# Differential attention inside a two-layer backbone: stacked split score products, a deeper tile pipeline, rotation and root on GpSimd

## What was changed

Scores: each float32 score product of 64 rows becomes two products of float32r operands with 128 rows. The key operand `kA[j]` holds the rounded keys in one half of the partitions and what the rounding left in the other half; `qH[j]` holds the rounded, already scaled queries in both halves, and `qL[j]` their remainder in one half and zeros in the other. ScalarE writes the rounded parts, VectorE the remainders.

Pipeline: the scores of tile n+1 are issued between the three transpose rounds of tile n-1, whose value product follows; output tiles are turned three tiles later, together with a later round. The weights `p0` have three buffers. The first exponential is no longer scaled by its sum: the mix uses the ratio of the two sums, and the normalisation at the end takes up the rest, with the epsilon multiplied by the squared sum. The maxima are written negated, and the exponential's scale is in the queries.

GpSimd: it rotates the keys (after the third tile) and the queries (after the sixth tile) of the next head in place, with a rotation table of a quarter of the width per sine or cosine. It also adds the epsilon, takes the power -0.5 and scales the output tile. ScalarE takes each tile's product, squares it and writes the turned output. The core of the diff follows; most lines that are taken away are shown above in the kernel and left out here.

```diff
     with ExitStack() as ctx:
...
+        tmp = sb("tmp", [P, NS, P])
+        rope = sb("rope", [P, 3, NS, DQK // 2])
+        kA = [sb(f"kA{j}", [P, NK * P], F32R) for j in range(2)]
+        qH = [sb(f"qH{j}", [P, T], F32R) for j in range(2)]
+        qL = [sb(f"qL{j}", [P, T], F32R) for j in range(2)]
         assert KEYS == T
...
+        p0 = [K.hT[:, 4], K.hT[:, 5], K.hT[:, 7]]
+        p1 = sb("p1", [P, 2, KEYS])
         aT = K.hT[:, 6]
...
+        o, raw, sq = sb("o", [P, 2, P]), sb("raw", [P, 2, P]), sb("sq", [P, P])
+        mx, sums = sb("negmax", [P, 2, 2]), sb("sums", [P, 2, 2])
...
         nlam = sb("nlam", [P, 1])
...
+        R = [0, 3 * PIECE]
         TR, AV = 6 * PIECE, 7 * PIECE
+        def half(j):
+            return slice(j * DQK, (j + 1) * DQK)
...
         def scores_ps(j, n_tiles):
...
+        LAG = 3
+        SESSIONS = 3 * NS + 1 + LAG - 1
+        def session(n, r):
+            return 3 * (n - 1) + r if n <= NT else 3 * NS + n - NT
+        def of_session(n, r):
+            p = rounds(keys_of(n - 1)[1])[r] if n <= NT else None
+            last = n > NT or r == len(rounds(keys_of(n - 1)[1])) - 1
+            return p, n - LAG if last and n >= LAG else None
+        def rotate(eng, which, h, t, sem, base):
+            src, off, come, per, roped = ((q, 0, s["q_in"], 16, s["q_roped"]), (k, 1, s["k_in"], 32, s["k_roped"]))[which]
+            turn = Steps(eng, sem)
+            turn.base = base
+            y = src[:, off:off + NS]
+            x = y.rearrange("p t (j a f) -> p t j a f", j=2, a=2)
+            tp = t.rearrange("p t (j a f) -> p t j a f", j=2, a=2)
+            wide = [rope[:, i].unsqueeze(2).to_broadcast([P, NS, n, DQK // 2]) for i, n in enumerate((4, 2, 2))]
+            eng.wait_ge(come, h * per + per)
+            turn.did(eng.tensor_tensor(tp[:, :, :, 0], x[:, :, :, 1], wide[1], ALU.mult))
+            turn.did(eng.tensor_tensor(tp[:, :, :, 1], x[:, :, :, 0], wide[2], ALU.mult))
+            turn.wait()
+            y4 = y.rearrange("p t (g f) -> p t g f", g=4)
+            turn.did(eng.tensor_tensor(y4, y4, wide[0], ALU.mult))
+            turn.wait()
+            eng.tensor_tensor(y, y, t, ALU.add).then_inc(roped, 1)
...
         with nc.Block() as block:
...
+                pool.dma_start(rope[:], d["rope"]).then_inc(s["rope_in"], 16)
+                load_k(0)
                 load_q(0)
...
                 load_v(0)
...
+                pool.memset(half_down[:], -0.5).then_inc(s["norm"], 1)
+                pool.wait_ge(s["rope_in"], 16)
+                rotate(pool, 1, 0, tmp[:], s["rope_pool"], 0)
+                def rescale(h, i):
+                    pool.wait_ge(s["squared"], h * NT + (i + 1))
+                    pool.wait_ge(s["tiny"], h * NT * 3 + 3 * i + 2)
+                    pool.sem_inc(s["order"], 1)
+                    b = slice(i % 2, i % 2 + 1)
+                    pool.tensor_tensor(norm[:, b], ss[:, b], en[:, i % 4:i % 4 + 1], ALU.add).then_inc(s["norm"], 1)
+                    pool.wait_ge(s["norm"], h * NT * 2 + 2 * i + 2)
+                    pool.tensor_tensor(rs[:, b], norm[:, b], half_down[:], ALU.pow).then_inc(s["norm"], 1)
+                    pool.wait_ge(s["norm"], h * NT * 2 + 2 * i + 3)
+                    if i >= 2:
+                        pool.wait_ge(s["turned"], h * SESSIONS + session(i - 2 + LAG, 2 if i - 2 + LAG < NT else 0) + 1)
+                    pool.sem_inc(s["order"], 1)
+                    pool.tensor_scalar(o[:, i % 2], raw[:, i % 2], rs[:, b], None, ALU.mult).then_inc(s["scaled"], 1)
+                def head(h, more):
+                    for i in range(NT):
+                        if more and i == 0:
+                            pool.wait_ge(s["k_turned"], h + 1)
+                            pool.sem_inc(s["order"], 1)
+                            load_k(h + 1)
+                            pool.wait_ge(s["q_turned"], h + 1)
+                            pool.sem_inc(s["order"], 1)
+                            load_q(h + 1)
+                        rescale(h, i)
+                        if more and i == 2:
+                            pool.wait_ge(s["k_roped"], h + 1)
+                            rotate(pool, 1, h + 1, tmp[:], s["rope_pool"], h * 6 + 3)
+                        if more and i == 5:
+                            pool.wait_ge(s["k_roped"], h + 2)
+                            rotate(pool, 0, h + 1, tmp[:], s["rope_pool"], h * 6 + 6)
+                    if more:
+                        pool.wait_ge(s["q_roped"], h + 2)
+                        pool.wait_ge(s["av"], (h + 1) * NT)
+                        pool.sem_inc(s["order"], 1)
+                        load_v(h + 1)
+                over_heads(pool, head)
...
                 def turn_k(h):
...
+                    pe.wait_ge(s["k_roped"], h + 1)
+                    pe.wait_ge(s["k_in"], h * 32 + 32)
                     for i in range(NK):
...
+                        mm = pe.transpose(K.ps[:, R[0] + i * P:R[0] + (i + 1) * P], k[:, i], K.c("ident"))
                     mm.then_inc(s["k_turned"], 1)
                 def turn_q(h):
...
+                    pe.wait_ge(s["q_roped"], h + 1)
                     for i in range(NT):
...
+                        mm = pe.transpose(K.ps[:, R[1] + i * P:R[1] + (i + 1) * P], q[:, i], K.c("ident"))
                     mm.then_inc(s["q_turned"], 1)
+                def score(h, i, j):
+                    k0, n = keys_of(i)
+                    if i == 0:
+                        pe.wait_ge(s["k_split"], h * 2 + 4)
+                        pe.wait_ge(s["q_split"], h * 2 + 2)
+                    else:
+                        pe.wait_ge(s["expd"], h * 2 * NT + (2 * (i - 1) + j + 1))
+                    for c, w in chunks(n):
+                        a = R[j] + c * PIECE
+                        for part in (qH, qL):
+                            mm = pe.matmul(K.ps[:, a:a + w], part[j][:, q_cols(i)], kA[j][:, k0 + c * CH:k0 + c * CH + w],
+                                           start=part is qH, stop=part is qL)
+                    mm.then_inc(s["scored"], 1)
+                def turn(h, n, r):
+                    if n <= NT and r >= len(rounds(keys_of(n - 1)[1])):
+                        return
+                    p, done = of_session(n, r)
+                    if p and r == 0:
+                        pe.wait_ge(s["mixed"], h * NT + n)
+                    if done is not None:
+                        pe.wait_ge(s["scaled"], h * NT + done + 1)
+                    pe.wait_ge(s["tr_free"], h * SESSIONS + session(n, r) + 1)
+                    at = TR
+                    if p:
+                        for y in range(p[0], p[0] + p[1]):
+                            mm = pe.transpose(K.ps[:, at:at + P], p0[(n - 1) % 3][:, y * P:(y + 1) * P], K.c("ident"))
+                            at += P
+                    if done is not None:
+                        mm = pe.transpose(K.ps[:, at:at + P], o[:, done % 2], K.c("ident"))
+                    mm.then_inc(s["turned"], 1)
+                def product(h, i):
+                    k0, n = keys_of(i)
+                    pe.wait_ge(s["tr_free"], h * SESSIONS + session(i + 1, len(rounds(n)) - 1) + 2)
+                    if i == 0:
+                        pe.wait_ge(s["v_in"], h * 32 + 32)
+                    pe.wait_ge(s["raw_out"], h * NT + i + 1)
+                    for y in range(n):
+                        mm = pe.matmul(K.ps[:, AV:AV + P], aT[:, y * P:(y + 1) * P], v[:, k0 // P + y], start=(y == 0), stop=(y == n - 1))
+                    mm.then_inc(s["av"], 1)
+                def between(h, more, n, j):
+                    if n < NT:
+                        score(h, n, j)
+                    elif more and n == NT:
+                        pe.wait_ge(s["expd"], h * 2 * NT + (2 * (NT - 1) + j + 1))
+                        if j == 0:
+                            turn_k(h + 1)
+                        else:
+                            turn_q(h + 1)
+                    elif more and n == NT + 2:
+                        score(h + 1, 0, j)
                 turn_k(0)
                 turn_q(0)
+                for j in range(2):
+                    score(0, 0, j)
                 def head(h, more):
...
+                    for n in range(NT + LAG):
+                        if n:
+                            turn(h, n, 0)
+                        between(h, more, n + 1, 0)
+                        if 0 < n <= NT:
+                            turn(h, n, 1)
+                        between(h, more, n + 1, 1)
+                        if 0 < n <= NT:
+                            turn(h, n, 2)
+                            product(h, n - 1)
                 over_heads(pe, head)
             @block.scalar
             def _(act):
...
+                act.sem_inc(s["tr_free"], 1)
+                act.sem_inc(s["raw_out"], 1)
...
+                def copy_k(h, j):
                     act.wait_ge(s["k_turned"], h + 1)
...
```

(137 more changed lines are left out.)

110 lines of the change are left out of this document (6 added, 104 removed).

## What the kernel has to compute

```python
def apply_rope(x, cos, sin):
    half = DQK_A // 2
    x1, x2 = x[..., :half], x[..., half:]
    return jnp.concatenate([x1 * c - x2 * s, x2 * c + x1 * s], axis=-1)   # latent q and k only

s = jnp.einsum('bqhjd,bkhjd->bhjqk', qblk, k) * DQK_A ** -0.5
p = jax.nn.softmax(s, axis=-1)
a = p[:, :, 0] - lam * p[:, :, 1]
o = jnp.einsum('bhqk,bkhe->bqhe', a, v)
o_a = rms_norm(o, g_attn) * (1.0 - lam_init)
```

## Where the time went without the edit

| what | value |
|---|---|
| time, median of 3 runs | 4802.41 us (4795.02 to 4803.56) |
| span of the profiled execution | 4797.8 us |
| busy over the span: PE, PEld, DVE, ACT, POOL | 83%, 71%, 28%, 23%, 5% |
| attention stage, first instruction to next stage's first | 642.46 to 1129.84 us |
| its first score product | 664.60 us |
| value product of one tile, 18 recorded passes, just after idle | 4.21 us |
| the same in the last full tile of the last head, from 1118.10 us | 2.28 us |
| ACT exponential of one 128x1152 part | 1.23 us |
| ACT table load, two per head | 1.28 us |
| ACT copy of all turned keys, of all turned queries | 1.21, 1.12 us |
| four transposes of a round at full clock (four records) | 0.66 us |
| DVE rotation of one of queries or keys, four operations | 1.23, 0.69, 0.69, 1.22 us |

### Profiler output for the unedited kernel

One profiled execution on the slowest core, in us unless ns is written; L12 is line 12 of the kernel. 1 busy time (PEld: TensorE's weight loads), 2 busy tenths in 40 slices (PEclk: granted clock), 3 DMA queues, 4 the chain that ended last, 5 costly groups with the idle time before them and its releaser, 6 DMA issues. The chain is left out here.

```text
span 4797.8 us, 60929 instructions
## 1 busy us (share of the span) xinstructions
PE 3961.8 (83%) x23810; PEld 3407.2 (71%) x23810; DVE 1364.4 (28%) x2327; ACT 1091.1 (23%) x2329; POOL 262.8 (5%) x393
## 2 busy tenths in 40 slices
PE   8789977773578399999995999877779579999993
PEld 1279755552444399999985999667664369999993
DVE  0131134444632511111103111177762421111111
ACT  0231123332521011111114111144431011111112
POOL 0000000000000001010100000000000001010100
PEclk9889976666678599999997999988989689999997
DMA  9612110001233077777771221111114147777773
GB/s 323 236 60 82 46 57 16 16 6 42 80 121 118 10 265 262 266 240 264 267 262 58 99 81 64 57 57 54 56 33 167 66 156 259 265 247 266 255 265 102
DMA packets 324232, 677.64 MB, mean 141 GB/s; under 512 B 19233, under 2 KB 42434, under 8 KB 323962
## 3 DMA queue, kind: packets, MB, share of 16 engines
q1 hardware_dynamic: 292396, 569.38, 33.1%
q0 software_dynamic: 29232, 105.82, 8.1%
q10 hardware_dynamic: 2498, 0.96, 0.1%
HBM read 591.83 MB, written 84.80 MB: 141 GB/s over the span
## 5 line engine op out<-in xcount | busy, mean ns | idle before, releaser
L1728 PE MATMUL ps<-moe_xT,weights 128*128 128x144 f32 x8192 | 1017.6, 287 | 5.7 <-ACT moe_xT L1772 5.7
L1728 PEld LDWEIGHTS ps<-moe_xT,weights 128*128 128x128 f32 x8192 | 1011.1, 191 | 6.4 <-ACT moe_xT L1772 5.8
L1755 PE MATMUL ps<-moe_hid,weights 128*128 128x144 f32 x4096 | 536.9, 296 | 1.4 <-DVE moe_hid L1828 1.4
L1755 PEld LDWEIGHTS ps<-moe_hid,weights 128*128 128x128 f32 x4096 | 530.0, 198 | 2.7 <-DVE moe_hid L1828 1.9
L1828 DVE TENSOR_TENSOR moe_hid<-moe_silu,ps 128x144 f32<-128x144 f32 x256 | 78.0, 305 | 1389.0 <-ACT moe_silu L1788 1389.0
L1788 ACT ACTIVATE moe_silu<-ps 128x144 f32<-128x144 f32 x256 | 74.3, 290 | 948.3 <-PE ps L1728 948.3
L1469 PE MATMUL ps<-weights,hT 128*128 128x512 f32 x576 | 265.0, 622 | 20.7 <-DVE out_tmp L1496 16.3
L593 PE MATMUL ps<-in_c_h_hi,in_c_w_hi 128*128 (+1 forms) x768 | 261.7, 341 | 13.4 <-DVE weights_lo L564 11.6
L593 PE MATMUL ps<-in_c_h_hi,weights_lo 128*128 (+1 forms) x768 | 260.1, 339 | 0.0
L593 PE MATMUL ps<-hT_lo,in_c_w_hi 128*128 (+1 forms) x768 | 258.5, 337 | 0.0
L1469 PEld LDWEIGHTS ps<-weights,hT 128*128 128x128 f32 x576 | 113.8, 200 | 163.1 <-issue 140.3
(11 more groups left out here) (391 smaller groups left out, 5465.0 us busy)
## 6 DMA issues: line engine op xcount, KB each, us to landing
weights<-in_w_gate_e SPq DMA_DIRECT2D x64, 2048.0 KB, 7.8
weights<-in_w_up_e SPq DMA_DIRECT2D x64, 2048.0 KB, 14.3
weights<-in_w_down_e SPq DMA_DIRECT2D x64, 2048.0 KB, 7.9
weights<-in_w_ada SPq DMA_DIRECT2D x24, 2048.0 KB, 8.0
weights<-in_w_in_c SPq DMA_DIRECT2D x10, 2048.0 KB, 9.2
feature_rows<-in_c_stage SPq DMA_DIRECT2D x96, 192.0 KB, 1.9
weights<-in_w_in_ab SPq DMA_DIRECT2D x7, 2048.0 KB, 7.7
token_rows<-in_ab_stage SPq DMA_DIRECT2D x36, 256.0 KB, 2.0
```

Source lines behind the costliest of these rows:

```text
L1728: mm = pe.matmul(K.ps[:, a:a + CAP], K.W[:, slot, k, col:col + P], xT[:, k, :], start=(k == 0), stop=(k == KT - 1))
L1755: mm = pe.matmul(K.ps[:, DN[dt % 2]:DN[dt % 2] + CAP], K.W[:, slot, k, col:col + P], hid[:, k, :], start=(k == 0), stop=(k == KT - 1))
```

## On the chip

The kernel now needs 2.6% less time.

The kernel after takes 4676.72 us (median of 4 runs, 4671.16 to 4683.98), against 4802.99 us (4795.02 to 4808.65): a ratio of 0.9738 with a 95% interval of 0.9724 to 0.9751, 126 us less. In the profiled executions the attention stage, from its first instruction to the next stage's first, shrinks from 1129.84 - 642.46 = 487.4 us to 1007.19 - 643.01 = 364.2 us, 123 us less. Behind it the two executions differ by 7 us the other way (4797.8 - 1129.84 = 3668.0 us against 4682.3 - 1007.19 = 3675.1 us), which is within the spread of the runs after. The gain lies in this stage alone.

What follows compares the result with a forecast made beforehand. The prediction took a tile-to-tile loop of maxima, mix, transposes and scores as the bound: eight tiles of 8.5 us (68 us) plus some 21 us give 89 us a head, 27 less, times four 107 us: 4695 us, range 4645 to 4745.

Steps and rivals of the forecast that it cites:

- the loop of two maxima, mix, four transposes and one score group: Attention tile in the new order: estimated 7.3 us at full clock, 8.5 us at expected clocks; eight tiles 68 us.
- the clock term: Attention tile loop: stretches from 7.3 us at full clock to 8.5 us at the clocks to be expected.
- VectorE's 4.7 us: VectorE per attention tile: 2 x 1.36 + 1.42 us plus three small ones, without a scaling pass and tiny bias steps.
- the nine transposes that it puts at 1.5 us together: TensorE's transposes per attention tile: an estimated 1.5 us, within 5.9 us of TensorE work.
- The score products: TensorE per attention tile: twelve single-pass products at 0.175 us, 2.1 us at full clock against 4.6 us before.
- The value product before: End of the old tile's chain: value product about 3.6 us; some 2.3 us at full clock.
- The change of head: Between heads: with the context tile some 21 us more, including transposes, six ScalarE copies, four VectorE subtractions and pipeline refill.
- The total: Whole kernel: 89 us a head, 27 us less, times four 107 us; predicted 4695 us.
- 115.8 us a head: Attention stage before: one head's time, taken as (1129.8 - 782.5) / 3.
- The first exponential came 4.0 us later in the stage: Start of the attention stage: the first head starts some 4 us later.
- Rotation on GpSimd: Queries rotated late, needed about one tile later: little is lost if GpSimd takes twice VectorE's 3.8 us.
- The strongest way to a slower kernel: GpSimd over 30 us per rotation, holding VectorE up; every head waits: about 4830 us; chance of slower 0.03.

## Looking back

### Why the prediction was right in its total, and where its terms were off

**The main cause.** The kernel got faster because a tile of the attention takes little more than half its time. In the last head, which has no rotation beside it, the eight full tiles of the attention take 92.1 us before (11.5 us each) and 52.9 us after (6.6 us each, 6.5 in a steady one). Two things did it, and each was tried alone. With only the split single-pass scores in the old order the eight tiles take 76.4 us, and with only the new order and float32 scores 72.4 us. So the cheaper scores are worth 15.7 us a head, the new pipeline 19.7 us, and both 39.2 us. The whole kernel gets 57 us faster with the split scores alone and 36 us with the new pipeline alone. Part of what is left of the 126 us is that GpSimd's rotation of the keys costs 31 us over three heads beside float32 scores, and 15 beside split ones. The new pipeline is here all of the change but the scores: also that VectorE no longer scales the first exponential (26.2 us over the stage before) and that GpSimd takes the root. How much each of these gives was not tried. Within the pipeline, issuing the two score groups between the transpose rounds is a large piece: with them issued ahead of the transposes instead, and nothing else changed, the whole kernel takes 4727.5 us instead of 4676.7, and a steady tile 7.9 us, because TensorE then stands 0.68 us for each of two copies by ScalarE.

**What bounds the tile.** The prediction named the loop of two maxima, mix, four transposes and one score group, and put it at 7.3 us at full clock and 8.5 us at the clocks it expected. The loop is right, as the steady tile shows: VectorE's maxima take 2.86 us, the small steps and the mix 1.84, the transposes and scores until the next maximum 1.81. It is 6.5 us, 2.0 less than forecast. Of these, 1.2 us are the clock term: the steady stretch from 690 to 708 us was granted 1.00. The prediction names no clock for its step from 7.3 to 8.5 us; if only what is not VectorE's 4.7 us in the loop stretches, it stands for about 0.68 (an estimate), near the 0.66 of before. The other 0.8 us were in the sum at full clock. The terms that the prediction has for it add up to 6.4 us: 4.7 us of VectorE, four of the nine transposes that it puts at 1.5 us together, and half of 2.1 us of scores. It put 0.9 us on top of them without a row. TensorE was idle only 2.1 of the 18 us, and the clock fell after a longer wait: to 0.86 in the stretch from 708 to 720 us, in which TensorE stood 3.68 us for the mix.

**The score products.** They were priced at 0.175 us for 384 columns, 2.1 us a tile at full clock, from the spacing in the projection stage. In the steady tiles they start 0.17 to 0.18 us apart after the first, and two groups of six take 1.15 us each, 2.3 us a tile. This term held. The value product before was read as some 3.6 us a tile, where its busy time gives 128.9 / 32 = 4.0; the sum does not use it.

**The change of head.** The prediction gave it 21 us together with the context tile. Measured from the context tile's first exponential to the next head's it was 27.7 us, against 23.2 us before. The prediction had counted the added copies and subtractions, and these were sized well: with the rotations on VectorE the change of head takes 21.9 us. What it had not counted is that TensorE would stand 4.3 us for the queries, nor the value product behind it at the lower clock (4.10 us at a granted clock of 0.53, against 2.27 at full clock), as the timeline of the kernel after has it:

```profile
733.65 1.26 POOL L713 TENSOR_TENSOR att_tmp<-att_q,att_rope 128x512 f32<-128x512 f32 x1
...
738.70 2.34 POOL L719 TENSOR_TENSOR att_q<-att_q,att_tmp 128x1024 f32<-128x1024 f32 x1
...
741.18 2.05 PE L814 MATMUL ps<-consts_sb,att_q 128*128 128x128 f32 x9 [4.34 <-POOL att_q L719]
...
744.28 4.10 PE L861 MATMUL ps<-att_v,hT 128*128 128x128 f32 x18 [0.62 <-ACT hT L938]
749.66 4.55 ACT L910 ACTIVATE att_qH<-ps 64x1152 fp32r<-64x1152 f32 x4
```

**The total.** The eight tiles came out shorter than forecast (58.5 us on average over the first three heads, where 68 were forecast) and the change of head longer, and the two errors nearly cancel: 89 us a head forecast, (933.53 - 674.86) / 3 = 86.2 us measured over three heads. That they cancel is luck, and it is why 4695 us was close to 4676.7 us. What is left of the miss is on the side of before: 115.8 us a head was taken from three heads of which the last has no change of head, while from one head's first exponential to the next one's it was (1023.79 - 670.31) / 3 = 117.8 us. So the first three heads became 31.6 us shorter each and the last one, to the end of the stage, 32.4 us (from 106.1 to 73.7), where 27 us each were forecast. The first exponential came 4.0 us later in the stage, as forecast, though the forecast's total left that out. Together that is the 123 us that the stage became shorter, against 107 forecast.

**Rotation on GpSimd: the step that failed.** The prediction said that with GpSimd at twice VectorE's 3.8 us little would be lost. GpSimd took about that, 8.4 us for the keys and 7.4 us for the queries, and yet it cost 24.5 us: with the rotations of the last three heads on VectorE the kernel takes 4652.2 us. What the prediction put at nearly nothing is the overlap with VectorE's work, and that the queries would be late. Two effects make it up. The first is in the tile beside the rotation of the keys, in the timeline of the kernel after:

```profile
709.75 1.20 DVE L1017 SCALAR_TENSOR_TENSOR att_factors<-att_sums,att_nlam,att_factors 128x1 f32<-128x1 f32 x1
...
710.98 3.58 DVE L1019 SCALAR_TENSOR_TENSOR hT<-att_p,att_factors,hT 128x1152 f32<-128x1152 f32 x1
711.00 2.34 POOL L717 TENSOR_TENSOR att_k<-att_k,att_rope 128x1024 f32<-128x1024 f32 x1
713.42 3.36 POOL L719 TENSOR_TENSOR att_k<-att_k,att_tmp 128x1024 f32<-128x1024 f32 x1
714.61 1.11 PE L847 MATMUL ps<-consts_sb,hT 128*128 128x128 f32 x4 [3.68 <-DVE hT L1019]
```

The mix takes 3.58 us instead of 1.42: it ends 1.2 us after GpSimd's 2.34 us instruction, and GpSimd's next one takes 3.36 us instead of 2.34. They exclude each other; their recorded starts are 0.02 us apart and do not show which was issued first. The tile takes 11.3 to 11.6 us instead of 6.5, some 5 us a head. With GpSimd kept as busy by instructions that only write, and the keys and queries of these heads left unrotated, the mix takes 1.42 us beside them and the tile 6.5 us again, so it is the reading that counts. The Trainium skill, SBUF — State Buffer, "Who interferes with whom", says just this: a VectorE instruction with two inputs in SBUF contends with a GpSimd instruction that reads SBUF, not with one that only writes, and the one that issues second is blocked until the first is done. The trace and the run with writes agree.

The second effect is the late queries. With the rotation on VectorE the change of head takes 21.9 us instead of 27.7. Moving GpSimd's rotation of the queries two tiles earlier, and that of the keys one tile, brings it to 21.0 us, but stretches a second full tile of each head to 11.3 us or more, and the total stays at 4677.3 us. The two effects make some 11 us a head, and VectorE's own rotations cost some 3 us a head, so about 8 us a head, 24 us in three heads, is the difference.

**The strongest way to a slower kernel** was that GpSimd needs over 30 us a rotation and holds VectorE up meanwhile. The holding up was real, and so was the wait for the queries, but with 7.4 to 8.4 us a rotation they cost about 5 us of one tile and 4.3 us at each change of head.

### What to carry to other kernels

Sum the loop that closes from tile to tile, not each engine's work, and do not carry TensorE's clock over from the old pipeline: it was 0.66 in a stretch before and 1.00 in the steady tiles after. Two changes that shorten different links of one chain should each be tried alone: here both were worth nearly half. Work moved to GpSimd is not free if it reads the on-chip memory while VectorE's critical instruction has two inputs there. Look for slack on VectorE itself first, and put work that stays on GpSimd beside VectorE instructions that read PSUM: in the kernel with the scores ahead of the transposes, two maxima took 2.62 us beside GpSimd's rotation of the keys and 2.62 us in the tile before it.

### What the runs showed of the hardware beyond that

- Even tiny VectorE instructions are held: a step on one column, 0.22 us alone, took 1.20 us in the kernel after and 2.38 us in the one with the new order and float32 scores. Each was beside a GpSimd instruction of 1.3 to 2.4 us.
- It works the other way too. In the kernel after, a VectorE mix that started at 731.79 us took its usual 1.42 us, and GpSimd's scaling of an output tile, started at 732.14 us beside it, took 1.54 us instead of 0.61.
- The same rotation instruction on 1024 columns took 2.34 us on GpSimd and 1.22 us on VectorE, a ratio of 1.9. The Trainium skill, GPSIMD Engine Reference, "3.1 Elementwise — side-by-side cycle accounting", has 1.96 for an addition of 2048 columns, which fits.
- VectorE's wait for GpSimd turned into a slower TensorE behind it: in the kernel with the new order and float32 scores, six score records took 2.20 us in the tile before, at a granted clock of 1.00, and 4.21 us after a wait of 3.94 us, at 0.52 (724 to 734 us). What the clock alone costs in the kernel after was not isolated.
